# Block layers: one score buffer for every attention group, and w_out in pieces between the last groups

**Trace summary.** How to read it: one execution, slowest core, us unless ns; L and a number is a source line. 1 busy time by engine, 2 the same in 40 slices (tenths; PEclk the granted TensorE clock), 3 DMA queues, 4 the chain that set the end, 5 groups by cost and what they waited for, 6 DMA issues and landing times.

```text
span 2113.0 us, 27808 instructions
## 1 busy us (share of the span) xinstructions
PE 1970.7 (93%) x11046; PEld 1695.0 (80%) x11046; DVE 1592.0 (75%) x1993; ACT 1192.9 (56%) x1638; POOL 26.9 (1%) x32
## 2 busy tenths in 40 slices
PE   6879999977999999999999999788899999989998
PEld 6869998866878787878787878678789988868997
DVE  4657887555898989898989899568479984746555
ACT  4434434433787777777777777456444445544443
POOL 0010000000000000000000000000000000000000
PEclk9989999988999999999999999999899999989999
DMA  7417886433988989898989899433058973214551
GB/s 289 159 60 266 333 349 246 170 112 117 368 330 337 348 327 347 336 341 342 343 331 348 337 342 357 149 140 117 23 194 341 353 280 127 102 39 153 196 181 59
DMA packets 71405, 512.02 MB, mean 242 GB/s; under 512 B 8162, under 2 KB 8546, under 8 KB 9826
## 3 DMA queue, kind: packets, MB, share of 16 engines
q1 hardware_dynamic: 69536, 504.40, 63.4%
q10 hardware_dynamic: 1732, 5.77, 0.8%
HBM read 509.08 MB, written 1.05 MB: 241 GB/s over the span
## 4 chain that ended last, share of the span: by engine, by line
PE 79%; DVE 13%; ACT 5%; issue 2%; POOL 1%; DMA 0%; POOLq 0%; ACTq 0%; SPq 0%; DVEq 0%
PE ps L516 24%; PE ps L518 23%; PE ps L517 23%; DVE w_lo L1238 6%; ACT w_hi L2000 2%; PE ps L871 2%; PE ps L718 1%; PE ps L670 1%; PE ps L525 1%; PE ps L684 1%; PE ps L889 1%; ACT score L2108 1%; POOL stat L2401 1%; PE ps L776 1%; PE ps L533 1%
## 5 line engine op out<-in xcount | busy, mean ns | idle before, releaser
L1238 DVE TENSOR_TENSOR w_lo<-ring,w_hi 128x1024 fp32r<-128x1024 f32 x862 | 1045.8, 1224 | 373.9 <-ACT w_hi L2000 347.8
L2000 ACT ACTIVATE w_hi<-ring 128x1024 fp32r<-128x1024 f32 x862 | 911.8, 1061 | 694.9 <-PE ps L518 688.5
L516 PE MATMUL ps<-w_hi,x_hi 128*128 128x512 f32 (+1 forms) x1072 | 416.3, 391 | 11.6 <-DVE x_lo L1507 5.7
L518 PE MATMUL ps<-w_hi,x_lo 128*128 128x512 f32 (+1 forms) x1072 | 408.7, 384 | 0.0
L517 PE MATMUL ps<-w_lo,x_hi 128*128 128x512 f32 (+1 forms) x1072 | 407.8, 383 | 0.0
L516 PE MATMUL ps<-x_hi,w_hi 128*128 128x256 f32 x1248 | 357.9, 287 | 8.6 <-DVE x_lo L1353 4.4
L517 PE MATMUL ps<-x_lo,w_hi 128*128 128x256 f32 x1248 | 354.2, 284 | 0.0
L518 PE MATMUL ps<-x_hi,w_lo 128*128 128x256 f32 x1248 | 354.0, 284 | 0.0
L516 PE MATMUL ps<-w_hi,h_hi 128*128 128x512 f32 (+1 forms) x716 | 285.4, 399 | 18.7 <-DVE h_lo L1753 15.8
L517 PE MATMUL ps<-w_lo,h_hi 128*128 128x512 f32 (+1 forms) x716 | 279.2, 390 | 0.0
L518 PE MATMUL ps<-w_hi,h_lo 128*128 128x512 f32 (+1 forms) x716 | 278.6, 389 | 0.0
(11 more groups left out here) (263 smaller groups left out, 1448.5 us busy)
## 6 DMA issues: line engine op xcount, KB each, us to landing
ring<-in_stream SPq DMA_DIRECT2D x479, 1024.0 KB, 4.9
con<-in_consts ACTq DMA_DIRECT2D x1, 2048.0 KB, 21.4
arena<-in_ln_rows ACTq DMA_DIRECT2D x3, 512.0 KB, 4.4
resid<-in_x SPq DMA_DIRECT2D x1, 1024.0 KB, 6.2
arena<-in_fin_row ACTq DMA_DIRECT2D x2, 512.0 KB, 3.7
out<-rows SPq DMA_DIRECT2D x2, 512.0 KB, 2.6
arena<-in_w_s ACTq DMA_DIRECT2D x1, 512.0 KB, 6.0
con<-in_consts ACTq DMA_DIRECT2D x1, 237.0 KB, 4.0
```

Of the source, the lines that this page charges most:

```text
L516: pe.matmul(out_, lhs[0], rhs[0], start=start, stop=False)
L518: return pe.matmul(out_, lhs[1], rhs[0], start=False, stop=stop)
L1238: dve.tensor_tensor(lo, ring[:, q % RING, a:a + HALF], hi.bitcast(F32), ALU.subtract)\
L2000: act.activation(half_buffer(m)[0], ring[:, q % RING, a:a + HALF], ACT.Copy).then_inc(hi_ready, 1)
```

**Old kernel.**

| what | value |
|---|---|
| median of 3 runs | 2114.14 us (2109.73 to 2114.74) |
| the profiled execution | 2114.8 us, span 2113.0 us |
| PE busy | 1970.7 us, 93% of the span |
| DVE busy | 1592.0 us, 75% |
| ACT busy | 1192.9 us, 56% |
| chain that ended last | PE 79%, DVE 13%, ACT 5% |
| mean granted clock | 0.967 |

**Reference program.**

```
h = rmsnorm(x, norm_mix_g[l]) * (1.0 + sc1) + sh1
z = h @ w_in[l]
za, zb, zc, zd = split_last(z, [SWA_COLS, MLA_COLS, NSA_COLS, MOBA_COLS])
o = jnp.concatenate([swa_mixer(za, ...), mla_mixer(zb, ...), nsa_mixer(zc, ...), moba_mixer(zd, ...)], axis=-1)
x = x + g1 * (o @ w_out[l])
h = rmsnorm(x, norm_mlp_g[l]) * (1.0 + sc2) + sh2
x = x + g2 * (jnp.square(jax.nn.relu(h @ w_up[l])) @ w_down[l])
```

**Modification.** All twelve groups of a block layer use the same score buffer. The order of the groups changes: the compressed branch comes before `mla`. The dense products are spread over the first seven steps. `w_out` is cut into eight pieces, one for each mixer and side of 512 columns; four of them stand between the last groups, and four behind. Each mixer's heads are transposed, rounded and split by themselves. The unread products in the attention are gone. The branch's addition reads its two sides from banks that aren't neighbours, so that it works in halves.

```diff
+GROUPS = 12
+MIXER_TILE = (0, 6, 4, 2)
+OUT_ORDER = ((0, 0), (1, 0), (2, 0), (0, 1), (1, 1), (2, 1), (3, 0), (3, 1))
...
-    return [(kind, qb, 0) for kind in ("swa", "moba", "nsas", "nsaw", "mla", "nsac") for qb in range(QB)]
+    return [(kind, qb, 0) for kind in ("swa", "moba", "nsas", "nsaw", "nsac", "mla") for qb in range(QB)]
...
-    return 0 if block_layer is not None and i <= TAIL else 2 * (g % 2)
+    return 0 if block_layer is not None else 2 * (g % 2)
...
-                    keep_warm(warm, 7)
                     transposes(i)
                     if i > first:
                         mix(i - 1)
-                    keep_warm(warm, 7)
...
+                def turn_mixer(n):
+
+                    if n == 2:
+                        pe.wait_ge(heads_ready, 3 + l)
+                    else:
+                        pe.wait_ge(mixed_kept, GROUP_BASE[1 + l] + (2, 4, None, 12)[n])
+                    pe.wait_ge(catT_kept, 6 + 4 * l + n)
+                    for f in range(2):
+                        for t in range(QB):
+                            c = slice((MIXER_TILE[n] + f) * P, (MIXER_TILE[n] + f + 1) * P)
+                            last = pe.transpose(ps[:, 7, f * S + t * P:f * S + (t + 1) * P], rows[:, t, c], ident)
+                    last.then_inc(catT_ready, 1)
...
+                def out_part(w, piece, t):
+
+                    n, h = piece
+                    pe.wait_ge(catT_kept, 6 + 4 * l + n + 1)
+                    for k in range(2):
+                        f = MIXER_TILE[n] + k
+                        out_end[0] = product(ps[:, (2, 0)[h] + t, :], [v[:, f, t * P:(t + 1) * P] for v in (x_hi, x_lo)],
+                                             [v[:, k, :] for v in w], n == 0 and k == 0, n == 3 and k == 1)
...
+                dense = [(lambda: in_tile(4), lambda: in_tile(5, (0,))),
+                         (lambda: in_tile(5, (1,)), lambda: in_tile(6, (0,))),
+                         (lambda: in_tile(6, (1,)), mla_queries),
+                         (mla_keys, mla_values),
+                         (lambda: both(lambda: compress(0, 0), lambda: compress(0, 1)), lambda: compress(1, 0)),
+                         (lambda: compress(1, 1), mla_rotations),
+                         (compressed_columns, compressed_heads),
+                         (lambda: turn_mixer(0), first_out),
+                         (lambda: turn_mixer(1), lambda: out_piece(1)),
+                         (both, both),
+                         (lambda: turn_mixer(2), lambda: out_piece(2)),
+                         (both, lambda: out_piece(3))]
...
                 for i, (first, second) in enumerate(dense):
+                    if i == 7:
+                        pe.wait_ge(cmp_kept, l + 1)
                     first()
...
-                    scores(i + 1)
+                    if i + 1 < GROUPS:
+                        scores(i + 1)
                     transposes(i)
                     second()
                     mix(i)
...
-                attention_rest(parts, TAIL, 12, 5)
-                pe.wait_ge(mixed_kept, GROUP_BASE[1 + l] + 12)
-                pe.wait_ge(heads_ready, 3 + l)
-                cat_transpose(8)
-                pe.wait_ge(catT_kept, 10 + 4 * l)
-                row_product(n0 + B_OUT, 4, branch=True)
+                out_piece(4)
+                turn_mixer(3)
+                w = []
+                for t in range(QB):
+                    for n, p in enumerate((5, 6, 7)):
+                        if t == 0:
+                            w.append(half_slot(2 * (n0 + B_OUT) + p, 2))
+                        out_part(w[n], OUT_ORDER[p], t)
+                        if t == 1:
+                            out_end[0].then_inc(half_done, 1)
+                    if t == 0:
+                        out_end[0].then_inc(first_rows, 1)
...
+                    for h in range(2):
+                        c = slice(h * BANK, (h + 1) * BANK)
+                        if apart:
+                            link(dve.tensor_tensor(rows[:, t, c], src[h], gate[:, c], ALU.mult))
+                            src[h] = rows[:, t, c]
+                        if t == 1 or apart:
+                            dve.tensor_tensor(resid[:, t, c], resid[:, t, c], src[h], ALU.add).then_inc(resid_ready, 1)
...
-                after_first = {3: keep_queries, 4: keep_values, 7: keep_columns}
-                after_second = {0: lambda: keep_input(n0, 4), 1: lambda: keep_input(n0, 5),
-                                2: lambda: keep_input(n0, 6), 3: keep_keys, 6: activate_blocks, 7: keep_blocks}
+                after_first = {0: lambda: keep_input(n0, 4), 1: lambda: keep_input(n0, 5), 2: lambda: keep_input(n0, 6),
+                               3: keep_keys, 5: activate_blocks, 6: keep_columns, 7: lambda: round_mixer(0),
+                               8: lambda: round_mixer(1), 10: lambda: round_mixer(2)}
+                after_second = {2: keep_queries, 3: keep_values, 6: keep_blocks}
```

More of the change, by code:

```diff
@@ L59 @@
 IN_BANK = (0, 1, 2, 3, 2, 3, 2)
-TAIL = 8
-STEP_HALVES = ((12, 13), (14, 15), (16, 17), (18, 19), (19, 20), (21, 22), (23, 23), (24, 24))
+STEP_HALVES = ((12, 14), (15, 16), (17, 18), (19, 19), (20, 22), (23, 24), (24, 24), (24, 24), (25, 25), (26, 26),
+               (26, 26), (27, 27))
+GROUPS = 12
+MIXER_TILE = (0, 6, 4, 2)
+OUT_ORDER = ((0, 0), (1, 0), (2, 0), (0, 1), (1, 1), (2, 1), (3, 0), (3, 1))
 W_QK = 0
@@ L538, in rowsT @@
                 if k in (1, 6, 7, 9):
-                    keep_warm(18, 2)
+                    keep_warm(18, 7 if k in (7, 9) else 2)
                 scaled(1)
@@ L644, in scores @@
                     b = score_bank(layer, g, i)
-                    if layer is not None and 1 <= i <= TAIL:
-                        pe.wait_ge(max_ready, g)
+                    if layer is not None:
+                        if i >= 1:
+                            pe.wait_ge(max_ready, g)
                     elif i >= 2:
@@ L723, in attention_parts, with attention_rest @@
                 return scores, transposes, mix
-            def attention_rest(parts, first, count, warm=0):
+            def attention_rest(parts, first, count):
                 scores, transposes, mix = parts
@@ new lines, in _, with out_piece @@
+                out_end = [None]
+                def out_part(w, piece, t):
[5 more added lines that the diff above has]
+                                             [v[:, k, :] for v in w], n == 0 and k == 0, n == 3 and k == 1)
+                def out_piece(p):
+                    w = half_slot(2 * (n0 + B_OUT) + p, 2)
+                    for t in range(QB):
+                        out_part(w, OUT_ORDER[p], t)
+                    out_end[0].then_inc(half_done, 1)
@@ new lines, in both, with first_out @@
+                def both(*parts_):
+                    for part in parts_:
+                        part()
+                def first_out():
+                    pe.wait_ge(mla_ready, l + 1)
+                    out_piece(0)
+                dense = [(lambda: in_tile(4), lambda: in_tile(5, (0,))),
[10 more added lines that the diff above has]
+                         (both, lambda: out_piece(3))]
@@ L1165, in _ @@
                         pe.wait_ge(projT_kept, job0 + 5)
-                    if i + 1 == TAIL:
+                    if i == 9:
                         pe.wait_ge(mla_ready, l + 1)
-                    scores(i + 1)
+                    if i + 1 < GROUPS:
+                        scores(i + 1)
                     transposes(i)
@@ L1171, in _ @@
                     mix(i)
-                scores(TAIL + 1)
-                pe.wait_ge(cmp_kept, l + 1)
-                attention_rest(parts, TAIL, 12, 5)
-                pe.wait_ge(mixed_kept, GROUP_BASE[1 + l] + 12)
-                pe.wait_ge(heads_ready, 3 + l)
-                cat_transpose(8)
-                pe.wait_ge(catT_kept, 10 + 4 * l)
-                row_product(n0 + B_OUT, 4, branch=True)
+                out_piece(4)
+                turn_mixer(3)
+                w = []
+                for t in range(QB):
+                    for n, p in enumerate((5, 6, 7)):
[3 more added lines that the diff above has]
+                        if t == 1:
+                            out_end[0].then_inc(half_done, 1)
+                    if t == 0:
+                        out_end[0].then_inc(first_rows, 1)
                 rowsT(7 + 2 * l)
@@ L1360, in _, with add_branch @@
             branches = [0]
-            def add_branch(k, end, gate=None, first_half=0):
+            def add_branch(k, end, gate=None, first_half=0, banks=((4, 5), (6, 7))):
                 split_to(2 * end)
                 branches[0] += 1
+                soon = gate is None or first_half
                 for t in range(QB):
@@ L1371, in add_branch @@
                         dve.wait_ge(half_done, 2 * end)
[L1372 to L1376, removed]
+                    apart = banks[t][1] != banks[t][0] + 1
```

(60 more changed lines are left out.)

**After the run.** Slower: a run takes 0.72% more time than it did.

With the change the kernel took 2123.05 us (median of 8 runs, 2121.14 to 2132.26), before 2114.43 us (8 runs, 2105.5 to 2114.92). The ratio of the runs is 1.0072, with a 95% interval from 1.0054 to 1.0090: slower by 0.7%, where 1.5% faster was forecast. The profiled execution after took 2122.06 us.

The account below looks back on a forecast made before the run. No engine is full in late attention; TensorE waits on a chain through VectorE and ScalarE. 9.8 + 3.0 + 4 + 6 - 7 gives about 16 us a layer, 32 us for two: 2083 us, range 2068 to 2104.

Parts of the forecast that it names:

- unread products left out: In each block layer's attention, 40 unread matmuls of 512 columns removed, at about 0.25 us each: 9.8 us saved a layer.
- waits around the transposes: Turning heads mixer by mixer takes waits of 1.14 and 1.89 us off the path: 3.0 us saved a layer.
- a gap behind the compressed blocks: The 5.53 us gap behind the compressed blocks' activation mostly goes, as they come a step earlier: 4 us a layer.
- a higher clock: From 1480 to 1500 us the granted clock was 0.61 and 0.71; denser work there gives back about 6 us.
- the second score buffer: The last groups lose it, so scores wait for the softmax before: about 1.5 us in each of five steps, 7 in all.
- The dense part with one step less: The dense part has one step less to hide in; that was thought to cost nearly nothing.
- The strongest rival: Without unread products the clock stays near 0.61 through some 45 us of late work: about 2140 us; chance of slower 0.07.
- the stretch of "only useful work": First block layer, 1488.21 to 1518.54 us, before w_out: 30.3 us with four groups of attention as the only useful work.

**Why the prediction was wrong.**

The main cause of the slower time is the packing of the dense products into seven steps, with VectorE's order left as it was. The packing alone (with the new order of the groups), put into the kernel before, made it 17.4 us slower (ratio 1.0083, interval 1.0062 to 1.0105). With the old dense part put back into the changed kernel, the loss was gone (2113.1 us, ratio 1.0004, interval 0.9994 to 1.0013). And with nothing but VectorE's order turned in two steps of the changed kernel, so that the low parts of the weights come first, the time was 2106.9 us, ratio 0.9980 to the kernel before, where the change had 1.0072: 16 us by the medians and 19 us by the ratios.

The forecast was 16 us won in each layer: 9.8 for unread products left out, 3.0 for waits around the transposes, 4 for a gap behind the compressed blocks, 6 for a higher clock, less 7 for the second score buffer. Step by step, with stretches of the first block layer:

- **The dense part with one step less "costs nearly nothing".** This step failed most: with the new order of the groups, the packing cost about 8.7 us a layer (half of 17.4; up to 4.6 us of it may belong to ten more unread products that this run held). The stretch from the projection's last tile to the end of the seventh group's mix holds none of those, and it was 13.6 us longer with the packing alone; some of that is work moved ahead. The first step now holds three tiles of 24 products, two of them ahead of the scores. So VectorE waits 3.40 us for scores while TensorE works, and then TensorE waits while VectorE does the softmax, scales the latents (4.62 us, of which the reciprocal is 3.35) and only then makes low parts. That wait is 4.72 us, and a second one, for low parts that stand behind the key's rotation in the fifth step, is 3.36 us: 8.1 us a layer. Before, the same reciprocal stood ahead of the low parts too, but TensorE had products ready meanwhile. With the low parts first in both steps that stretch took 68.65 us in place of 77.32, and with the first step alone turned 72.67 us. So each of the two orders was worth 4 to 5 us there.
- **Why VectorE's block is long: a reciprocal is not one more elementwise operation.** It took 3.35 us for 128x512, where the subtraction of 128x512 that splits a mixer's heads took 0.68 us. The Trainium skill, in "VectorE: DVE Perf Modes", section "First, the fixed hardware budget", says that the reciprocal is an iterative division with a repeat count of 8; a reciprocal 4.9 times as long as the subtraction agrees with the direction of that.
- **Leaving out the unread products saves 9.8 us a layer.** The sign was wrong. With 40 of them put back into four late steps, the changed kernel took 2116.1 us, ratio 1.0022 in place of 1.0072, about 5 us a layer *less*. They fell into waits and held the clock: the stretch from the seventh group's mix to the end of `w_out` ran at 1.00 in place of 0.82, and took 52.73 us in place of 58.43.
- **Denser work brings the clock back, 6 us.** It failed with the step above: the clock of that stretch fell from 0.87 to 0.82. The pieces of `w_out` did not fill the waits, because each stands behind its own chain of turning, rounding and splitting, and VectorE comes to that split only after the softmax that the program puts ahead of it. (The split ahead of the softmax was not tried.) The largest idle times in the stretch are 2.75, 2.35, 2.60 and 2.18 us, three of the four ahead of a turn or a piece that waits for its own mixer or for a softmax queued before it. After them products ran at the lower level, 0.63 us a record in place of 0.39. The Trainium skill, in "TensorE: Matmul & The Clock Gate", section "What's actually happening", says: "the default state is throttled, and activity releases the throttle"; the stretch at 1.00 with more products in it agrees.
- **The waits around the transposes go, 3.0 us.** They multiplied instead. One wait of 1.89 us for the split of all heads became waits of 0.22, 2.18 and 2.60 us for the splits of three mixers, and the wait of 1.14 us for the last heads became one of 2.35 us in the middle of the groups: 7.35 us in place of 3.03.
- **The gap of 5.53 us behind the compressed blocks goes, 4 us.** It did go from that place, but the next use of the bank waits 2.75 us for the copies of the compressed heads. With the packing alone, and so the blocks earlier, the stretch behind the seventh group's mix was 3.8 us shorter than before, and a wait of 3.96 us for the rotated queries stood near its start; no run separates these.
- **The strongest rival, a clock near 0.61 in the late steps, 2140 us.** Its mechanism took part, at 0.82 in the mean. But it is the smaller of the two losses that the runs could undo, 0.50% against 0.92%, and they nearly add: both undone gave a ratio of 0.9937.

One row was also misread: what begins at 1488.21 us in the kernel before is a group's mix; the last dense products begin at 1486.89 us. That moves the stretch of "only useful work" by 1.3 us, and no term of the sum hangs on it.

So the new late steps, with the old dense part, came out even. With the low parts first and the unread products back the time was 2099.8 us, a gain of 13 us by the ratio (10 by the medians), 5 to 7 us a layer of the 16 forecast. How much of the remainder is the single score buffer was not tried: the banks of the second one hold sums of `w_out` in the late steps.

**What to carry to other kernels.**

When dense products are packed closer, look at the queue of the engine that prepares their operands: what stood there behind other work for free, because TensorE had products in hand, may now be waited for. Count what was meant to fill a wait only if its own inputs are ready by then; a piece that waits for the same engines opens a wait of its own. And unread products that fall into TensorE's idle time can be worth more than they cost, as the 40 here were; check the granted clock of the stretch before they are counted as savings.

**What the runs showed of the hardware.**

After the change, waits of no more than 2.75 us, scattered among short bursts of work, went with a granted clock of 0.66 and 0.67 in two stretches of 10 us. Forty extra matmuls in the late steps made them 5.7 us shorter. And behind the wait of 4.72 us the next 24 products ran from 1436.25 to 1441.73 us, 5.48 us, where such a tile elsewhere in that layer took 3.11 us: there a wait cost its length and then a slower stretch behind it.

The length of a wait alone does not tell this. In the kernel before, the same tile of 24 products stands behind a wait of 2.34 us in the first block layer and of 2.33 us in the second. These are the windows of the two tiles (bounds, length, busy us of each engine, PEclk, DMA, GB/s):

```profile
1449.43:1452.54 3.11, 3.11 (x26) 2.98 (x26) 1.37 (x4) 0.00 (x0) 0.00 (x0) 1.00 0.52 219
1817.45:1822.90 5.45, 5.45 (x26) 5.22 (x26) 1.35 (x4) 0.00 (x0) 0.00 (x0) 0.50 0.30 126
```

In one execution the same tile behind the same wait ran at the full level and at the lower one, 2.3 us apart. So a difference of a few us between two profiles needs the medians of many runs beside it.
